# DeltaNet input projections moved from the recurrent stage to the stage before it, and the state's bf16 copy written directly

**Profile.** The page is one execution under the profiler, slowest core; times in us unless marked ns, Lnnn a source line. Parts: engine busy times, 40 slices in busy tenths (PEclk is TensorE's granted clock), DMA queues, the critical chain, the costliest instruction groups (busy, mean ns, idle before and its releaser), DMA issues.

```text
span 10029.4 us, 132056 instructions; the slowest of 8 cores (10011.4 to 10029.4 us)
## 1 busy us (share of the span) xinstructions
PE 4862.3 (48%) x41880; PEld 3277.6 (33%) x41880; DVE 4584.2 (46%) x9940; ACT 3170.9 (32%) x6831; POOL 2599.1 (26%) x3516
## 2 busy tenths in 40 slices
PE   0454454444545545545444554544545455454454
PEld 0333333333333333333333333333333333333333
DVE  1344444444444444444444444444444444444444
ACT  0233333333333333333333333333333333333333
POOL 1122222222222222222222222222222222222222
PEclk8666666666666666666666666666666666666666
DMA  4000000000000000000000000000000000000000
GB/s 141 29 9 9 5 9 5 9 9 9 5 9 5 9 9 9 5 5 9 9 9 9 5 5 9 9 9 5 9 5 9 9 9 5 9 5 9 9 9 5
DMA packets 33515, 117.12 MB, mean 12 GB/s; under 512 B 3776, under 2 KB 5952, under 8 KB 32704
## 3 DMA queue, kind: packets, MB, share of 16 engines
q1 hardware_dynamic: 32832, 108.67, 3.3%
HBM read 75.10 MB, written 33.55 MB: 11 GB/s over the span
## 4 chain that ended last, share of the span: by engine, by line
PE 36%; DVE 20%; ACT 16%; issue 14%; POOL 7%; DMA 6%; DVEq 1%; ACTq 0%; POOLq 0%; SPq 0%
PE psum L292 33%; ACT scratch L305 7%; POOL scratch L308 5%; DVE cs L317 4%; PE psum L295 3%; DVE Pp L308 2%; DMA xs<-x 2%; ACT Aa L321 2%; POOL xs L308 2%; DVE gs L308 2%; DVE cs L312 2%; DMA out<-xs 2%; DMA xs<-wall 1%; ACT tT L321 1%; ACT sq L305 1%
## 5 line engine op out<-in xcount | busy, mean ns | idle before, releaser
L308 POOL TENSOR_TENSOR scratch<-scratch,swam 128x1024 bf16<-128x1024 bf16 (+1 forms) x256 | 533.9, 2086 | 3748.0 <-ACT scratch L305 3719.4
L305 ACT ACTIVATE scratch<-psum 128x1024 bf16<-128x1024 f32 (+2 forms) x896 | 695.6, 776 | 2268.2 <-PE psum L292 2250.8
L292 PE MATMUL psum<-tT,Wf 128*128 128x128 bf16 x13312 | 1298.1, 268 | 160.2 <-ACT tT L321 158.9
L292 PEld LDWEIGHTS psum<-tT,Wf 128*128 128x128 bf16 x13312 | 1135.9, 125 | 192.9 <-issue 192.9
L308 POOL TENSOR_TENSOR xs<-xs,scratch 128x512 f32<-128x512 f32 x256 | 389.8, 1523 | 1344.1 <-DVE scratch L317 1344.1
L292 PE MATMUL psum<-sq,cst 128*128 128x512 f32 x256 | 261.8, 1126 | 980.6 <-DVE sq L308 980.6
L292 PE MATMUL psum<-Wt,tT 128*128 128x512 bf16 (+2 forms) x4096 | 719.8, 319 | 0.9 <-DVE QM L308 0.9
L308 DVE TENSOR_TENSOR Pp<-Pp,psum 128x512 bf16<-128x512 bf16 x640 | 439.0, 686 | 532.4 <-PE psum L295 342.2
L317 DVE SCALAR_TENSOR_TENSOR cs<-DFw,pvec_s,cs 128x128 f32<-128x128 f32 x1536 | 590.4, 384 | 168.5 <-DVE cs L317 10.6
L321 ACT CAST Aa<-psum 128x512 bf16<-128x512 f32 x640 | 374.2, 585 | 672.9 <-PE psum L292 667.2
L292 PE MATMUL psum<-Vc,scratch 128*128 128x65 bf16 x2016 | 151.2, 240 | 817.7 <-POOL scratch L308 734.0
(11 more groups left out here) (140 smaller groups left out, 10674.4 us busy)
## 6 DMA issues: line engine op xcount, KB each, us to landing
xs<-x SPq DMA_DIRECT2D x64, 512.0 KB, 3.5
out<-xs SPq DMA_DIRECT2D x64, 512.0 KB, 2.6
xs<-wall SPq DMA_DIRECT2D x48, 512.0 KB, 4.4
xs<-wall SPq DMA_DIRECT2D x16, 320.0 KB, 3.5
xs<-wkv SPq DMA_DIRECT2D x8, 512.0 KB, 4.5
xs<-mem SPq DMA_DIRECT2D x8, 512.0 KB, 3.7
rowb_s<-rowb SPq DMA_DIRECT2D x1, 1104.0 KB, 6.6
xs<-wall SPq DMA_DIRECT2D x16, 68.0 KB, 2.7
```

Of the source, the lines that this page charges most:

```text
L292: K.op("pe", lambda e: e.matmul(out, lhsT, rhs, start=start, stop=stop), reads, writes)
L305: K.op("act", lambda e: e.activation(out, in_, func, **kw), reads, writes)
L308: K.op(eng, lambda e: e.tensor_tensor(out, in0, in1, op), reads, writes)
```

**Starting point.**

| what | value |
|---|---|
| time, median of 3 | 10043.25 us (10033.27 to 10069.35) |
| the profiled execution: time, span of the slowest core | 10030.95 us, 10029.4 us |
| busy: PE, DVE, ACT, POOL | 4862.3, 4584.2, 3170.9, 2599.1 us (48, 46, 32, 26%) |
| granted TensorE clock, mean of the core | 0.66 |
| chain that ended last, by engine | PE 36%, DVE 20%, ACT 16%, issue 14%, POOL 7%, DMA 6% |
| window mask on POOL, 256 times | 2086 ns each |

**Reference program.**

```
h = RMSNorm_pre(x)
[q_a,k_a,v_a | q_d,k_d,v_d,beta,alpha | q_m | gate] = h @ W_in
A: sliding-window (128) attention, 8 heads, 2 KV heads, a sink per head
B: gated DeltaNet, 4 heads of 64: causal conv of 4 taps and silu on q_d,k_d,v_d; L2 norm of q,k;
   in chunks of 64:  v_new = u - w @ S;  o = (q*exp(g)) @ S + intra @ v_new
                     S = S*exp(g_last) + (k*exp(g_last-g))^T @ v_new
M: attention of 4 heads into 256 memory tokens
y = (concat[A,B,M] * silu(gate)) @ W_out
x = x + RMSNorm_post(y)          # x (16, 4096, 1024), two layers
```

**Patch.** The six DeltaNet feature chunks and the eight beta/alpha columns are projected at the end of genP, in genP's PSUM banks, one step earlier; the copy of beta/alpha goes to ScalarE. As genP(k+1) now ends the use of its normalised input, both sequences share one buffer for it, and the freed half holds the squares, now bf16, of the L2 norm, which a bf16 block matrix sums. A counter only orders the emission: the projections of k are emitted after the convolution of k-1. In the state loop, VectorE writes the new state twice, to bf16 and then to f32, in place of f32 and a cast.

```diff
-        hTs = [tT[:, 0], tT[:, 1]]
+        hTs = [tT[:, 0], tT[:, 0]]
+        sqb = tT[:, 1].rearrange("p k t -> p (k t)")[:, 0:512]
...
+        CP("dve", bonesb[:, :], cst[:, C_BONES:C_BONES + 128], (b_c,), (b_c2,))
...
@@ genP, at its end
+            while qconv_done[0] < k - 1:
+                yield
+            for c in range(4):
+                projF(cP[0], b_cP[0], c, 5 + c, l, hT, b_hT)
+                yield
+            CP("dve", DFw[:, 0:4, 3:131], v3(cP[0], 4), (), (b_cP[0], b_DFw))
+            projF(cP[1], b_cP[1], 0, 9, l, hT, b_hT)
+            yield
+            projF(cP[1], b_cP[1], 1, 10, l, hT, b_hT)
+            for kc in range(8):
+                MM(cP[1][:, 256:264], hT[:, kc, :], Wt[:, l, kc, 128:136], (b_hT,), (b_cP[1],),
+                   start=(kc == 0), stop=(kc == 7))
+            CP("dve", DFw[:, 4:6, 3:131], v3(cP[1][:, 0:256], 2), (), (b_cP[1], b_DFw))
+            CP("act", scG[:, BA:BA + 8], cP[1][:, 256:264], (), (b_cP[1], b_BA))
+            yield
...
@@ genQ, at its start
-            for c in range(4):
-                projF(gA, b_gA, c, 5 + c, l, hT, b_hT)
-                yield
-            CP("dve", DFw[:, 0:4, 3:131], v3(gA, 4), (), (b_gA, b_DFw))
-            projF(gB, b_gB, 0, 9, l, hT, b_hT)
-            yield
-            projF(gB, b_gB, 1, 10, l, hT, b_hT)
-            for kc in range(8):
-                MM(gB[:, 256:264], hT[:, kc, :], Wt[:, l, kc, 128:136], (b_hT,), (b_gB,),
-                   start=(kc == 0), stop=(kc == 7))
-            CP("dve", DFw[:, 4:6, 3:131], v3(gB[:, 0:256], 2), (), (b_gB, b_DFw))
-            CP("dve", scG[:, BA:BA + 8], gB[:, 256:264], (), (b_gB, b_scG))
-            yield
...
@@ genQ, L2 norm
-                TT("dve", sqf, csf, csf, ALU.mult, (b_cs,), (b_sq,))
-                MM(gA, bones, sqf, (b_sq, b_c), (b_gA,))
+                TT("dve", sqb[:, :], csf, csf, ALU.mult, (b_cs,), (b_sqb,))
+                MM(gA, bonesb[:, :], sqb[:, :], (b_sqb, b_c2), (b_gA,))
...
@@ genQ, state loop
                 for pair in range(2):
+                    STT(Sbfl[:, pair, :], S32l[:, pair, :], eG[:, pair, 64 * j2 + 63:64 * j2 + 64],
+                        gTf[:, pair * 64:(pair + 1) * 64], ALU.mult, ALU.add, (b_eG, b_S32), (b_gT, b_Sbf))
+                yield
+                for pair in range(2):
                     STT(S32l[:, pair, :], S32l[:, pair, :], eG[:, pair, 64 * j2 + 63:64 * j2 + 64],
                         gTf[:, pair * 64:(pair + 1) * 64], ALU.mult, ALU.add, (b_eG,), (b_gT, b_S32))
-                yield
-                CP("dve", Sbfl, S32l, (b_S32,), (b_Sbf,))
                 yield
```

More of the change, by code:

```diff
@@ L234, in build @@
         sc = sb("sc", [128, 64], F32)
+        bonesb = sb("bonesb", [128, 128], BF16)
         gs = sb("gs", [128, 4, 512], F32)
@@ L445, in build @@
         b_sgs = [bf("sg0"), bf("sg1")]
-        b_hTs = [bf("hT0"), bf("hT1")]
+        b_hTs = [bf("hT0"), bf("hT0")]
         b_QF, b_MF, b_V = bf("QF"), bf("MF"), bf("V")
@@ L452, in build @@
         b_S32, b_Sbf = bf("S32"), bf("Sbf")
-        b_scG, b_tmpv, b_csv = bf("scG"), bf("tmpv"), bf("csv")
+        b_scG, b_tmpv, b_csv, b_BA, b_sqb = bf("scG"), bf("tmpv"), bf("csv"), bf("BA"), bf("sqb")
         tmpv = gs[:, 3, 256:512]
@@ L488, in projF, with genP @@
                    (b_hT,), (bbank,), start=(kc == 0), stop=(kc == 7))
-        def genP(s, b, l):
+        qconv_done = [-1]
+        def genP(s, b, l, k):
             slot = s
@@ L623, in genR, with genQ @@
                 DMA(out_d[i * 128:(i + 1) * 128, :], xt, d_o[slot], (bx,), ())
-        def genQ(s, b, l):
-            hT, b_hT = hTs[s], b_hTs[s]
+        def genQ(s, b, l, k):
             mixed, bmG = mixeds[s], b_mixG[s]
@@ L656, in y1 @@
             def y1():
-                ACT(scG[:, BETA:BETA + 4], scG[:, BA:BA + 4], AF.Exp, (), (b_scG,), scale=-1.0)
+                ACT(scG[:, BETA:BETA + 4], scG[:, BA:BA + 4], AF.Exp, (b_BA,), (b_scG,), scale=-1.0)
                 TT("dve", scG[:, GRAW:GRAW + 4], scG[:, BA + 4:BA + 8], rowb[:, l, RB_DTB:RB_DTB + 4], ALU.add,
-                   (b_c,), (b_scG,))
+                   (b_c, b_BA), (b_scG,))
             def y2():
@@ L774, in genQ @@
                 yield
+            qconv_done[0] = k
             ACT(tmpv, csv, AF.Exp, (b_csv,), (b_tmpv,), scale=-1.0)
@@ L882, in build @@
         if NSEQ >= 2:
-            drain(genP(*steps[0]))
+            drain(genP(*steps[0], 0))
             for k in range(nst):
@@ L888, in build @@
                 if k + 1 < nst:
-                    side.append(genP(*steps[k + 1]))
-                interleave(genQ(*steps[k]), chain(*side), IL_RATIO, 1)
+                    side.append(genP(*steps[k + 1], k + 1))
+                interleave(genQ(*steps[k], k), chain(*side), IL_RATIO, 1)
             drain(genR(*steps[nst - 1]))
         else:
-            for st_ in steps:
-                drain(genP(*st_))
-                drain(genQ(*st_))
+            for k, st_ in enumerate(steps):
+                qconv_done[0] = k
+                drain(genP(*st_, k))
+                drain(genQ(*st_, k))
                 drain(genR(*st_))
```

**Effect.** The kernel now needs 7.5% more time.

| what | before | changed |
|---|---|---|
| median time, runs side by side | 10034.15 us | 10792.13 us (10786.46 to 10823.13) |
| ratio | | 1.0753, 95% interval 1.0738 to 1.0768 |
| busy PE, DVE, ACT, POOL | 4862.3, 4584.2, 3170.9, 2599.1 us | 4879.2, 4587.4, 3160.9, 2514.2 us |
| chain that ended last: PE, POOL, ACT, DVE | 36, 7, 16, 20% | 31, 20, 18, 11% |

A forecast was written before the change was run, and what follows sets the result against it. In-order queues were taken as the bound; minus 1, 1.5 and 0.6, plus 1.5, and about 1 us gained from R's later work made -2.6 us a step, -330 us over 128 steps: 9710 us, range 9450 to 10010.

The forecast's parts named there:

- No engine is busy half of the time: Whole step of about 76 us: in-order queues bound it, and every wait saved on genQ's serial chain counts 128 times.
- The move itself saves about 1 us: Six chunk projections, genQ's front to genP's end: only transposes and scheduling around them are saved, about 1 us a step.
- one window group alone gives 1 us that the longer lone tail takes back: Attention group without genQ's state loop beside it: may give 1 us; a longer lone tail takes about that back.
- The multiply behind the v convolution costs 1.5 us: R's gating multiply on GpSimd queues behind both v convolutions; its transposes precede the decay matmul on TensorE: plus 1.5 us.
- The bf16 block sum saves 1.5 us: Block-sum matmul on genQ's chain, 2.05 us in f32, gets shorter in bf16: minus 1.5 us a step.
- The direct bf16 state saves 0.6 us: State loop: the cast, 227 ns twice a step, and its handover leave the chain: minus 0.6 us.
- About 1 us gained as genR's ScalarE and VectorE work leaves the convolution stretch: Convolution stretch: R's later ScalarE and VectorE work no longer runs there, about 1 us a step gained.
- The strongest way to the other side: Late multiply and R's work in the inversion stall two queues by 4 us a step: 10150 us; slower given 0.15.

**Why the prediction was wrong.**

**The main cause.** The kernel was predicted to gain 330 us and lost 758. Two streams of instructions are interleaved by a fixed ratio: the recurrent stage (genQ), and the other work, which is the last step's gating, output projection and post norm (genR), then the next step's attention (genP). The projections used to be six slices at the front of the recurrent stage, and beside them stood the first three slices of the other work (the gating multiply on GpSimd, its transposes, the first output matmuls). Taking them out put every slice of the other work three places later against the recurrent chain, in queues that run in order. With the kernel before left as it was and only this offset made, it took 10793.37 us, 1.0747 times its time; the whole change took 10792.13 us, 1.0753 times. So the offset alone makes the whole loss. What the new buffers, banks and early writes cost, less what the two small edits save, is nothing on balance in this order; how much each is was not parted.

**Its two parts.** In the changed kernel, emitting only the gating multiply ahead of the recurrent stage, all other slices in place, gave 10311.63 us: the multiply's place costs 480 us, 3.75 us a step. Moving all other slices up by one place as well gave 9897.57 us, another 414 us, 3.2 us a step. (Together that is more than the 758 us lost, since the last order is 1.5% faster than before.) The first part is seen in the changed kernel's timeline: the multiply runs at 5022.32 us behind 7.7 us of v convolution, genR's transposes wait for it, the ScalarE copy of the transposes waits for them, and that copy holds up the small exponential behind it in ScalarE's queue, on which the input of the decay matmul (the f32 matmul that sums the decay factors) depends. With the multiply alone moved, the stage of convolution and decay falls from 26.0 to 21.5 us. The second part is a sum of three: with everything one place up the convolution falls by another 1.8 us, the inversion grows by 3.2 us, and the stage with the state loop and the window attention falls from 24.5 us (26.6 in steps that wait for a load of x) to 21.0. That last stage is where the change lost most, 25.5 us against 22.0 before. In the changed kernel the second half of the gate projection lands between the two chunks of the state loop; ScalarE shows it:

```profile
5070.68 0.60 ACT L307 ACTIVATE scratch<-psum 128x512 bf16<-128x512 f32 x1 [5.15 <-PE psum L294]
5071.37 1.35 ACT L307 ACTIVATE scratch<-scratch 128x512 bf16<-128x512 bf16 x2
5072.74 0.37 ACT L323 CAST ksv<-psum 64x256 bf16<-64x256 f32 x1
```

The cast of the second chunk's first product (ksv<-psum) was ready for its turn when the four 64-column matmuls of 5070.46 us had ended, and starts at 5072.74 behind the gate's three activations; the window scores (QM,KF), emitted behind the matmuls that need this cast, start at 5073.65. From the first chunk's first matmul (5062.99) to these scores it is 10.7 us, where it was 4.3 us before (5073.07 to 5077.35). On TensorE in the changed kernel:

```profile
5062.99 0.31 PE L294 MATMUL psum<-Sbf,kTz 128*64 128x64 bf16 x4
...
5067.09 3.44 PE L294 MATMUL psum<-Wt,tT 128*128 128x512 bf16 x8
5070.46 0.31 PE L294 MATMUL psum<-Sbf,kTz 128*64 128x64 bf16 x4
...
5073.65 1.01 PE L294 MATMUL psum<-QM,KF 128*128 128x512 bf16 x2
```

And in the kernel before:

```profile
5073.07 0.31 PE L292 MATMUL psum<-Sbf,kTz 128*64 128x64 bf16 x4
...
5077.35 1.03 PE L292 MATMUL psum<-QM,KF 128*128 128x512 bf16 x2
```

Then the second window group runs with the recurrent stage at its end, and its 2.11 us mask on GpSimd stands behind the recurrent stage's last multiply (5081.24, mask at 5081.92), which before came after the mask (5086.61 and 5088.68). Which of these small displacements is worth how much was not tried one by one; that they make up the stage's 3.5 us is read from one step's timeline and argued, not shown by a run. Steps that wait for a load of x lost more than the others, 7.5 against 5.5 us: the residual add that the store waits for stood behind the v silu product and two key products on GpSimd, and ScalarE waited 8.95 us for the load of x in one such step against 5.75 us in one of before.

**Step by step.**

- *No engine is busy half of the time, so the order of slices sets the time, and a wait saved on the recurrent chain counts in full.* The first half was right and is the main lesson. The second was wrong here: a block-sum matmul 1.5 us shorter, alone in the old order, was worth 0.64 us a step.
- *The move itself saves about 1 us, and one window group alone gives 1 us that the longer lone tail takes back.* Wrong, and the failing step. All that the shift of the other work does was put at -0.5 us a step (-1 for the move, +1.5 for the multiply, -1 for genR's later work); the offset alone measured about +6 us. The state loop and window attention were put at nothing, and their stage got 3.5 us longer: the tail was judged by what runs in it and not by what each queue holds ahead of what. Nor do the runs show a gain of the move in a better order: with the first three slices of the other work emitted ahead of the recurrent stage, the changed kernel took 9972.48 us, a ratio of 0.9930, where the bf16 sum alone gave 0.9905 and the state's edit alone 0.9960. That order is not quite the old one: the copy of genR's transposes stands ahead of the first small exponential there, and the decay matmul starts 1.1 us later than before, so the move's own worth stays open.
- *The multiply behind the v convolution costs 1.5 us.* The mechanism was right, the size was not: 3.75 us a step. By the rows it was taken from, the multiply would end at 5034.4, 1.1 us after the decay matmul's old start, and the transposes add 1.01 us; how 1.5 came of that isn't said. It took TensorE's queue alone, with the decay matmul just behind the transposes, and left out the way through ScalarE: the copy of 1.01 us, then the exponential on which the matmul's input depends, then the VectorE product of 0.69 us. The decay matmul came 4.5 us late.
- *The bf16 block sum saves 1.5 us.* Alone it saved 0.64 us a step (82.5 us in all). The matmul did shrink by 1.5 us (2.05 to 0.59 us), and it started as long after the last copy into the convolution window as before (19.3 us); the k transposes came only 1 us earlier, so the slices behind it absorbed part of the gain. With every slice of the other work three places later it had half as much to save: there the f32 matmul took 1.10 us, the bf16 one 0.38.
- *The direct bf16 state saves 0.6 us.* Alone it saved 0.33 us a step, 0.996 of the time.
- *About 1 us gained as genR's ScalarE and VectorE work leaves the convolution stretch.* It did leave, and the squaring there fell from 1751 to 685 ns; but that work went into the inversion, which grew by 1 to 2.5 us.
- *The strongest way to the other side, 4 us a step lost in two stalled queues, 10150 us.* It named the right place, the late multiply and genR's work in the inversion, but as a remote case and too small; its time still counts the other savings in full, and the stage of state loop and window attention was not in it at all.

**What the small edits are worth in a good order.** The changed kernel with everything one place up took 9897.57 us, 1.5% below before; the two small edits alone gave 82.5 and 43 us, whose sum, 125 us, would put the kernel before at 9,909 us (an estimate; the two were not run together). By that estimate about 11 us of the gain are left for the move and the new order.

**What to carry to other kernels.**

When two streams of instructions are interleaved by a fixed ratio into in-order queues, taking slices out of one shifts the whole of the other: count the slices, write down for each queue what now stands ahead of what, and price the first instruction that falls behind a long one. Before judging such a change, run the old kernel with only the shift; here that edit of four lines gave 10793 us, the whole result. A saving is first measured alone in the order in which it will stand: 1.5 us less of matmul was worth 0.64 us in the old order, and in the new one the f32 matmul itself was only half as long. And putting a number of slices back in front does not give back the old order: look at what then stands ahead in each queue.

**What the runs showed of the hardware.**

- The squaring of a 128x512 f32 tile on VectorE takes 685 ns or about 1740 ns, whatever its output type. It is long in each order in which GpSimd's residual add (128x512 f32) has just started (5026.34 us for the add, 5026.65 for the squaring, in the changed kernel with three slices of the other work emitted first), and short in the changed kernel and in the old one with only the offset, where the add comes later and takes 1262 instead of 1525 ns. The Trainium skill, page "SBUF — State Buffer", section "Who interferes with whom", states that a VectorE instruction with two SBUF inputs contends with a GpSimd instruction that reads SBUF, and that the one that comes second is blocked. By that rule the squaring waits for the add and then runs; the trace agrees, since the 1.2 us left of the add and the 0.69 us of the squaring alone make 1.89 us, near the measured 1.75. By the same rule the choice of bf16 for the squares can't shorten it, as the run with the bf16 sum alone shows (1738 ns). The state's cast (Sbf<-S) is long beside GpSimd too, in the kernel before with only the offset made: it started 0.4 us into GpSimd's window mask, took 1.81 us and ended within 0.1 us of the mask's end, where it took 0.23 us 8 us earlier. Its mean there was 1.02 us, against 0.23 us in the kernel before. Its timelines of DVE and POOL:

```profile
5046.64 0.23 DVE L323 CAST Sbf<-S 128x128 bf16<-128x128 f32 x1
5054.22 2.12 POOL L308 TENSOR_TENSOR scratch<-scratch,swam 128x1024 bf16<-128x1024 bf16 x1 [27.74 <-ACT scratch L305]
5054.61 1.81 DVE L323 CAST Sbf<-S 128x128 bf16<-128x128 f32 x1
```
- The f32 block-sum matmul took 2.05 us after VectorE work during which TensorE had idled for 7.68 us, and 1.10 us close behind genR's output matmuls. The granted clock was 0.50 in the stretch of the first (5043.05 to 5045.10 us, the kernel before), the 1.2 GHz level, and 1.00 in that of the second (5013.66 to 5014.76 us, the kernel before with only the offset), the 2.4 GHz level. The mean granted clock of the cores hardly differs between the kernels (0.66 before, 0.658 to 0.668 changed, 0.67 with only the offset), so the loss of 7.5% is not one of clock.
